# Windowed attention's softmax spread over three engines: shift and scaling on GpSimd, one exponential for two heads, sums on VectorE

### Which function is being tuned?

```python
def window_attention(q, k, v, rel_table, sink):
    ...
    s = jnp.einsum('bnqkgd,bnskd->bnkgqs', qb, kb) * scale + bias
    s = jnp.where(valid[None, :, None, None], s, MASK_VALUE)
    m = jnp.maximum(jnp.max(s, axis=-1, keepdims=True), sk)
    e = jnp.exp(s - m)
    p = e / (jnp.sum(e, axis=-1, keepdims=True) + jnp.exp(sk - m))
    o = jnp.einsum('bnkgqs,bnskd->bnqkgd', p.astype(v.dtype), vb)
...
def reference(...):
    ...
    oa = global_attention(qa, ka, va) * jax.nn.silu(ga)
    ob = window_attention(qb, kb, vb, rel_table, sink_b[l]) * jax.nn.silu(gb)
    y = jnp.concatenate([oa, ob], axis=-1) @ w_out[l]
    x = x + gate[:, None, :] * rms_norm(y, g_post[l])
```

### What was edited?

GpSimd subtracts each head's maximum from its scores (in place, one operation for each head), and scales each head by itself instead of four at once. ScalarE exponentiates two heads in one operation without a bias and without a sum, at every second pair. VectorE sums two heads in one reduction two pairs after that exponential stands in its list. The reciprocal comes at the end of pairs 2 and 6 of a group, the scaling in the pairs after those (3 and 7), ahead of the shift of that pair's head.

```diff
@@ GpSimd's list of work
-            for n in range(NT):
-                for hb in range(2):
-                    pool_b_norm(e, n, hb)
...
+            for m in range(nM + 4):
+                q = (m - 7) // 4
+                if m >= 7 and m % 4 == 3:
+                    pool_b_norm(e, q // 2, q % 2)
+                if m < nM:
+                    pool_b_shift(e, m // 8, m % 8)
+                if m >= 7 and m % 4 == 3:
+                    pool_late_loads(e, q // 2, q % 2)
...
-            e.tensor_tensor(out=P4[hb][:, :, jsl], in0=s4[hb][:, :, jsl], in1=den[:, i0:i0 + 4].unsqueeze(2).broadcast_to([128, 4, 128 * (c1 - c0)]),
-                            op=ALU.mult).then_inc(s_bn, 1)
+            for h in range(4):
+                e.tensor_scalar(out=P4[hb][:, h, jsl], in0=s4[hb][:, h, jsl], scalar1=den[:, i0 + h:i0 + h + 1], scalar2=1.0,
+                                op0=ALU.mult, op1=ALU.mult).then_inc(s_bn, 1)
+
+        def pool_b_shift(e, n, h):
+            c0, c1 = keys(n)
+            t = s4[h // 4][:, h % 4, 128 * c0:128 * c1]
+            e.wait_ge(s_ttr, 8 * n + h + 1)
+            e.tensor_scalar(out=t, in0=t, scalar1=-1.0, scalar2=nm[:, 8 * n + h:8 * n + h + 1], op0=ALU.mult, op1=ALU.add).then_inc(s_bsh, 1)
@@ ScalarE
-                if 1 <= m <= nM:
-                    act_b_exp(e, (m - 1) // 8, (m - 1) % 8)
+                if m >= 2 and m % 2 == 0:
+                    act_b_exp(e, (m - 2) // 2)
...
-            e.wait_ge(s_ttr, 8 * n + h + 1)
-            e.activation(out=t, in_=t, func=AF.Exp, scale=-1.0, bias=nm[:, 8 * n + h:8 * n + h + 1], accum_out=den[:, 8 * n + h:8 * n + h + 1]).then_inc(s_bex, 1)
...
+            n, j = p // 4, p % 4
+            c0, c1 = keys(n)
+            t = s4[j // 2][:, 2 * (j % 2):2 * (j % 2) + 2, 128 * c0:128 * c1]
+            e.wait_ge(s_bsh, 2 * p + 2)
+            e.activation(out=t, in_=t, func=AF.Exp).then_inc(s_bex, 1)
@@ VectorE
                 if m < nM:
                     dve_b_scores(e, G, k8)
+                if m >= 4 and m % 2 == 0 and m < nM + 3:
+                    dve_b_sum(e, (m - 4) // 2)
...
-                if m >= 2 and m - 2 < nM and (m - 2) % 4 == 3:
-                    dve_b_den(e, (m - 2) // 8, ((m - 2) % 8) // 4)
+                if m >= 6 and m % 4 == 2 and m < nM + 3:
+                    dve_b_den(e, (m - 6) // 8, (m - 6) // 4 % 2)
...
             if n >= 1 and h % 4 == 0:
-                e.wait_ge(s_bn, 2 * (n - 1) + hb + 1)
+                e.wait_ge(s_bn, 4 * (2 * (n - 1) + hb) + 4)
...
+        def dve_b_sum(e, p):
+            n, j = p // 4, p % 4
+            c0, c1 = keys(n)
+            e.wait_ge(s_bex, p + 1)
+            e.tensor_reduce(out=den[:, 2 * p:2 * p + 2], in_=s4[j // 2][:, 2 * (j % 2):2 * (j % 2) + 2, 128 * c0:128 * c1], axis=AX.X, op=ALU.add).then_inc(s_bsm, 1)
```

More of the change, by code:

```diff
@@ L260, in build_program @@
         s_bden, s_br, s_bn, s_bpv, s_bo = sem("s_bden"), sem("s_br"), sem("s_bn"), sem("s_bpv"), sem("s_bo")
-        s_bp0 = sem("s_bp0")
+        s_bp0, s_bsh, s_bsm = sem("s_bp0"), sem("s_bsh"), sem("s_bsm")
         s_y, s_ysq, s_yln, s_yrstd, s_yt, s_yadd = sem("s_y"), sem("s_ysq"), sem("s_yln"), sem("s_yrstd"), sem("s_yt"), sem("s_yadd")
@@ L362, in sp_program @@
                 for hb in range(2):
-                    e.wait_ge(s_bn, 2 * n + hb + 1)
+                    e.wait_ge(s_bn, 4 * (2 * n + hb) + 4)
                     if n == 0:
@@ new lines, in pool_late_loads @@
+        def pool_late_loads(e, n, hb):
+            if n >= 13 and n < 15:
+                for ch in (4 * (n - 13) + 2 * hb, 4 * (n - 13) + 2 * hb + 1):
+                    if ch == 4:
+                        e.wait_ge(s_g2, 2)
+                    e.dma_start(out=woslot[SLOT_WO[ch]], in_=wout_v[:, ch, :]).then_inc(d_wo[ch], 16)
+            if n == 4 and hb == 1:
+                e.wait_ge(s_f, number[("ga", 0, 3)] + 1)
+                e.dma_start(out=wslot[SLOT_GA[3]], in_=wcol_v[8]).then_inc(d_slot[SLOT_GA[3]], 16)
+            if n == 11 and hb == 1:
+                e.wait_ge(s_f, number[("qb", 3, 3)] + 1)
+                e.dma_start(out=wgate, in_=wada_v[4]).then_inc(d_wgate, 16)
+            if n == 12 and hb == 1:
+                e.wait_ge(s_f, number[("gb", 3, 3)] + 1)
+                e.wait_ge(s_g1, 1)
+                e.dma_start(out=wgate, in_=wada_v[5]).then_inc(d_wgate, 16)
@@ L886, in act_tanh, with act_b_exp @@
             e.activation(out=etmp[g % 2], in_=xg[g % 2], func=AF.Tanh, scale=0.5).then_inc(s_tanh, 1)
-        def act_b_exp(e, n, h):
+        def act_b_exp(e, p):
+            n, j = p // 4, p % 4
             c0, c1 = keys(n)
-            jsl = slice(128 * c0, 128 * c1)
-            t = s4[h // 4][:, h % 4, jsl]
-            e.wait_ge(s_ttr, 8 * n + h + 1)
-            e.activation(out=t, in_=t, func=AF.Exp, scale=-1.0, bias=nm[:, 8 * n + h:8 * n + h + 1], accum_out=den[:, 8 * n + h:8 * n + h + 1]).then_inc(s_bex, 1)
-            if h % 4 == 3:
-                i0 = 8 * n + h - 3
-                e.wait_ge(s_bts, 2 * n + h // 4 + 1)
+            t = s4[j // 2][:, 2 * (j % 2):2 * (j % 2) + 2, 128 * c0:128 * c1]
+            e.wait_ge(s_bsh, 2 * p + 2)
+            e.activation(out=t, in_=t, func=AF.Exp).then_inc(s_bex, 1)
+            if j % 2 == 1:
+                i0 = 8 * n + 4 * (j // 2)
+                e.wait_ge(s_bts, p // 2 + 1)
                 e.activation(out=es[:, i0:i0 + 4], in_=es[:, i0:i0 + 4], func=AF.Exp).then_inc(s_bes, 1)
@@ L1132, in dve_b_den @@
             k = 2 * n + hb
-            e.wait_ge(s_bex, 4 * k + 4)
+            e.wait_ge(s_bsm, 2 * k + 2)
             e.wait_ge(s_bes, k + 1)
```

### What does the profiler show before the change?

The page is one execution under the profiler, slowest core; times in us unless marked ns, Lnnn a source line. Parts: engine busy times, 40 slices in busy tenths (PEclk is TensorE's granted clock), DMA queues, the critical chain, the costliest instruction groups (busy, mean ns, idle before and its releaser), DMA issues.

```text
span 547.9 us, 12767 instructions; the slowest of 8 cores (542.2 to 547.9 us)
## 1 busy us (share of the span) xinstructions
PE 445.5 (81%) x4102; PEld 222.5 (41%) x4102; DVE 296.8 (54%) x660; ACT 413.8 (76%) x738; POOL 161.0 (29%) x108
## 2 busy tenths in 40 slices
PE   1047399788889898898898898898898979899994
PEld 0033165344334444444444444444444434444441
DVE  1346477774035645556546556546556544356876
ACT  1113956244599999999999999999999979953442
POOL 5002797457002222322422322322321423220000
PEclk9999789899889999999999999999999987799998
DMA  6999678442701121221231221131226565999983
GB/s 162 328 323 347 216 192 189 135 131 56 138 1 31 32 57 31 46 45 30 50 59 30 43 48 31 31 59 31 38 49 110 93 83 73 113 164 337 336 317 153
DMA packets 74291, 64.86 MB, mean 118 GB/s; under 512 B 54114, under 2 KB 65138, under 8 KB 73076
## 3 DMA queue, kind: packets, MB, share of 16 engines
q1 hardware_dynamic: 68788, 50.58, 34.2%
q0 software_dynamic: 5440, 13.47, 13.4%
HBM read 48.12 MB, written 10.50 MB: 107 GB/s over the span
## 4 chain that ended last, share of the span: by engine, by line
PE 36%; ACT 18%; DMA 16%; issue 16%; POOL 6%; DVE 5%; SPq 2%; ACTq 0%; DVEq 0%; POOLq 0%
ACT big L879 12%; PE psum L770 10%; PE psum L657 6%; DMA big<-big 6%; DMA big<-w_ada 6%; PE psum L672 5%; ACT big L893 5%; PE psum L716 5%; DMA scr<-row 4%; PE psum L639 2%; PE psum L603 2%; PE psum L744 2%; DVE big L1123 2%; POOL big L498 2%; POOL big L474 1%
## 5 line engine op out<-in xcount | busy, mean ns | idle before, releaser
L879 ACT ACTIVATE big<-psum 128x1024 bf16<-128x1024 f32 x256 | 267.8, 1182 | 7.5 <-PE psum L658 7.4
L498 POOL TENSOR_TENSOR big<-big 128x1536 bf16<-128x1536 f32 (+1 forms) x32 | 84.7, 2648 | 221.6 <-DVE big L1137 221.6
L1123 DVE CUSTOM_DVE_ANT_0 big<-psum,big 128x384 f32<-128x384 f32 (+1 forms) x128 | 76.7, 599 | 112.9 <-PE psum L744 112.1
L657 PE MATMUL psum<-big 64*128 64x512 bf16 x256 | 97.9, 391 | 37.3 <-ACT big L879 30.0
L658 PE MATMUL psum<-big 64*128 64x512 bf16 x256 | 100.0, 399 | 0.0
L893 ACT ACTIVATE big<-big 128x384 f32<-128x384 f32 (+1 forms) x128 | 98.8, 772 | 0.4 <-DVE big L1123 0.4
L716 PE MATMUL psum<-big 128*128 128x512 bf16 x352 | 92.9, 387 | 0.0
L672 PE MATMUL psum<-big 128*128 128x65 bf16 x2048 | 87.7, 196 | 0.3 <-ACT big L879 0.2
L672 PEld LDWEIGHTS psum<-big 128*128 128x128 bf16 x2048 | 72.1, 99 | 38.2 <-issue 37.9
L657 PEld LDWEIGHTS psum<-big 64*128 64x128 bf16 x256 | 23.0, 93 | 120.6 <-issue 120.0
L770 PE MATMUL psum<-big 128*128 128x512 bf16 x256 | 55.7, 379 | 0.4 <-issue 0.4
(11 more groups left out here) (113 smaller groups left out, 514.8 us busy)
## 6 DMA issues: line engine op xcount, KB each, us to landing
big<-x SPq DMA_DIRECT2D x28, 512.0 KB, 10.7
big<-w_ada SPq DMA_DIRECT2D x4, 2048.0 KB, 22.5
out<-big SPq DMA_DIRECT2D x15, 512.0 KB, 5.7
big<-w_col POOLq DMA_DIRECT2D x13, 256.0 KB, 8.6
big<-big SPq DMA_DIRECT2D x80, 32.0 KB, 3.8
big<-w_q SPq DMA_DIRECT2D x2, 1024.0 KB, 18.9
big<-x POOLq DMA_DIRECT2D x4, 512.0 KB, 7.5
scr<-row POOLq DMA_DIRECT2D x1, 2048.0 KB, 24.3
```

The lines of the kernel that those rows point to most:

```text
L498: e.tensor_tensor(out=P4[hb][:, :, jsl], in0=s4[hb][:, :, jsl], in1=den[:, i0:i0 + 4].unsqueeze(2).broadcast_to([128, 4, 128 * (c1 - c0)]) ...
L657: e.matmul(bank(sL), QKA[lo, 4, ksl], QKA[lo, hp, qsl], start=True, stop=True)
L879: e.activation(out=PT[i % 4], in_=psum[:, sL:sL + 2, :], func=AF.Exp, scale=0.125).then_inc(s_exp, 1)
L1123: e.tensor_tensor_reduce(out=s4[hb][:, h % 4, jsl], in0=bank(7)[:, 0:128 * (c1 - c0)], in1=BT[:, h, jsl], scale=-0.125, scalar=nsink[:, h: ...
```

### How fast was the old version?

| | |
|---|---|
| time, median of 3 runs (lowest to highest) | 550.53 us (548.82 to 553.61) |
| the profiled execution: its time, span of its slowest core | 549.82 us, 547.9 us |
| spans of the 8 cores | 542.2 to 547.9 us |
| TensorE matmul busy | 445.5 us (81%) |
| ScalarE busy | 413.8 us (76%) |
| VectorE busy | 296.8 us (54%) |
| GpSimd busy | 161.0 us (29%) |
| chain that ended last: TensorE, ScalarE, DMA, issue | 36%, 18%, 16%, 16% |

### What was expected?

The prediction took ScalarE, full where attention A and B run together, as the bound. Waits of 3.05 us a group against 2.0 saved, times 16 groups, lose 17 us, some absorbed at the ends: 563 us, range 541 to 582.

### What happened to the run time?

Run time went up by 8.5%.

The changed kernel takes 599.79 us (median of 4 runs, 596.0 to 601.59), against 552.07 us for the kernel before on the same occasions: a ratio of 1.0849, 95% interval 1.0768 to 1.0929. It is 8.5% slower. The forecast was slower, 563 us, at most 582. One run of the last experiment's kernel took 615.03 us, with the four cores of one die at a granted clock of 0.81 to 0.83 where the others had 0.93 or more, and is left out of its median.

What follows compares the result with a forecast made beforehand.

Steps and rivals of the forecast that it cites:

- ScalarE sets the pace: Where attention A and B run together, ScalarE is busy 50.00 of 50 us, TensorE 44.38.
- a late exponential holds A: ScalarE runs in order, so a late exponential of B holds the next ones of A.
- the waits: ScalarE waiting for GpSimd's shift: 1.9 + 0.7 + 0.45 = 3.05 us a group.
- GpSimd's cost of one head: One head on GpSimd about 0.45 us, by 1.12 us for 1024 elements; four heads of scaling 1.8 us.
- the 5.7 forecast: Scaling and pair 7's shift done 5.7 us after pair 6's scores began; ScalarE wants that shift after 3.8.
- The short wait of 0.45 us: Away from pairs 2 and 6, the shift, 1.25 us after scores began, can miss a slot at 0.8 once.
- the saving: On ScalarE, two heads' exponentials cost 0.7 us instead of 1.2: 0.5 saved in two pairs, 2 a group.
- The balance: Per group of eight pairs, 3.05 us of waits against 2.0 saved: 1 us lost, times 16 groups.
- the load of VectorE's sums: VectorE gains a sum of 0.95 us in two pairs, estimated from 0.62 for 384 elements; fits by average.

Runs made afterwards that it cites:

- the last experiment's kernel: The changed kernel without the second load of gate weights (1 MB, issued by GpSimd in pair 3 of group 13): 592.6 us, ratio 1.0788 to the kernel before.

### Why the direction was right and the size too small

**The main cause.** ScalarE takes B's exponential in order, between the exponentials of A, and the new chain ahead of it (scores, sum, reciprocal, four scalings and the shift) ends later than its place in the list comes up. ScalarE waited 60.5 to 64.6 us for the shift on each core, and with it A's exponentials and TensorE. With the same work and only the exponential placed one pair later those waits fell to about 4 us and the kernel took 550.92 us, the time of the kernel before (ratio 0.9999), in place of 599.79.

**Right: ScalarE sets the pace, and a late exponential holds A.** The forecast set the waits at 3.05 us a group of eight pairs (1.9 after pair 6, 0.7 after pair 2, 0.45 once elsewhere), against 2.0 saved. The long waits came where it put them, after pairs 2 and 6, and the short ones at the places without a scaling.

**Too small: the waits.** They were 3.6 us a group by the list of waits, and ScalarE was idle 4.1 us a group in all ((200 - 164.47) us over the 69 pairs in 200 us, times 8), 0.4 of it for TensorE. The step that failed is GpSimd's cost of one head: 0.45 us had been taken in proportion from 1.12 us for 1,024 elements, and it was 0.585 us for 384; 256 elements took 0.47. From these two sizes one can estimate a part of about 0.25 us that each operation pays whatever its length. So four scalings and a shift took 2.8 us instead of 2.25. After pair 2 the chain was 5.3 us long (293.59 to 298.87) instead of 4.5, and the wait 1.46 us there, 1.13 in the mean of twelve groups, instead of 0.7. After pair 6 the same error stayed hidden, by luck: VectorE needed 2.4 or 3.0 us from the scores to the reciprocal, where the forecast had 3.4, so the chain was 5.6 or 6.2 us long, close to the 5.7 forecast; ScalarE came 4.1 us after the scores in the mean instead of 3.8, with a tanh of 0.5 us in between that the forecast left out; and the wait was 1.7 us in the mean instead of 1.9. The short wait of 0.45 us was expected once a group; the two places for it had 0.75 us a group together.

The Trainium skill, "GPSIMD Engine Reference", section 4.1, has one-input elementwise work on GpSimd at roughly line rate. The trace agrees for the slope: 0.88 ns for each element between 256 and 384, where VectorE's sums took 1.24 (0.95 us for 768). The fixed part is what such a ratio leaves out.

**Too large: the saving.** This is the second term that was mis-sized. The exponential of two heads occupied 0.75 us, close to the 0.7 forecast. But ScalarE's busy time fell from 2.56 us a pair to 2.38 (164.47 us over 69 pairs), 1.4 us a group and not 2.0. Part of it is overlap: two exponentials of A in a row are 1.94 us long and cost 1.81 when the next instruction follows at once; before a wait the last tenth isn't hidden, and there are three or four such places in a group. The balance is 4.1 - 1.4 = 2.7 us a group, where the forecast had 1.05: waits 1.05 us too short and a saving 0.6 too large. Times 16 groups that is 43 us instead of 17; the exponentials of A took 34 to 51 us longer, core by core.

**Not in the sum: the slowest core.** The forecast reckoned with one core, and the metric takes the slowest. The spans, 542.2 to 547.9 us before, are 582.5 to 597.5 after. On the slowest core TensorE waited 9.7 us for one transpose that took 20.2 us to land, beside a load of gate weights; ScalarE was held 8.2 us by it. Without that load the long wait did not appear and the kernel took 592.6 us, a difference that doesn't clear its interval, so what held the transpose is not shown. TensorE's granted clock, 1.00 on all cores from 200 to 400 us before, was 0.96 to 0.98 there; what that cost is not shown either.

**Not the cause: the load of VectorE's sums.** They took 0.95 us each, as estimated. With the shift alone undone and the sums kept, the kernel took 553.41 us, 0.5% above the kernel before. The Trainium skill, "VectorE: DVE Perf Modes", section "The perf-mode tier table", lists tensor_reduce with its slowest mode only. The trace agrees in so far as the sum was no faster than other work there: 768 float32 elements took 0.95 us, 0.8 elements for each ns, and a pass over 512 took 0.68 us, 0.75. VectorE had the time for it: it was busy 37.76 of 50 us without the shift, and ScalarE 49.89. As a link the sum did count, for it stands in the chain ahead of the reciprocal, 0.95 us long in the 5.6 after pair 6.

**Why the saving did not show even without the waits.** With the exponential one pair later the middle of the stage ran at 2.45 us a pair instead of 2.56, and the kernel as a whole was no faster. TensorE's waits for B's transposed weights near the end, 5.6 to 18.0 us a core, stand where the gain went. The transposes there landed in 6.2 to 12.3 us (one in 17.2), no slower than the 8.0 to 12.3 us of the kernel before; but TensorE wanted them 7.6 us after the scaling in the mean instead of 10.5, as the scaling comes one pair later. That this is the whole of it was not tried.

### What carries over to other kernels?

Work that is moved off the busiest engine must still come back in time for that engine's list: write down when each link of the new chain ends and when the in-order engine will reach the instruction that needs it, with each operation's fixed cost in it. If the sum doesn't close, move the consumer one step later before moving the work anywhere else; here one step was worth the whole 8.5%. Then look at what stands behind the chain: the transposes after the scaling had lost the room in which they used to land. Where an engine alternates between old and new pieces, the new piece that feeds the bottleneck goes first (here that gave back half of the loss), and whoever waits for the old one is then the next to look at.

### What did the runs show of the hardware?

TensorE's granted clock, 1.00 on all cores from 200 to 400 us before, was 0.96 to 0.98 there in the changed kernel; a value between the two levels of 1.2 and 2.4 GHz is a mean over the stretch. Windows of that kernel, core 1:

```profile
345.50:357.00 11.50, 9.67 (x99) 4.53 (x96) 7.03 (x17) 10.19 (x13) 2.72 (x5) 0.85 0.24 36
357.00:368.50 11.50, 8.83 (x78) 3.87 (x76) 6.81 (x17) 7.93 (x11) 4.04 (x8) 0.85 0.18 36
368.50:380.00 11.50, 9.07 (x106) 4.59 (x104) 7.25 (x17) 9.88 (x13) 4.63 (x9) 1.00 0.19 36
```

In the second stretch, at 0.85, TensorE got through 78 matmuls and ScalarE through 7.93 us of work; in the next, at 1.00, 106 and 9.88; but the first, at 0.85 too, had 99 and 10.19. Six such stretches of this core lie at 0.85 between 184 and 438 us, with 8.7 us of ScalarE's work in the mean, against 9.8 in the nineteen at 1.00 between 161 and 449. ScalarE's longest wait up to 430 us, 2.66 us, lies in the second stretch (359.38). Not all cores are alike: core 0 held 1.00 from 200 to 350 us in the same execution. With the exponential one pair later the clock was 1.00 from 200 to 400 us again, on all eight cores. So the lower clock goes together with the waits; whether the waits brought it down, and how much of the missing work is the clock's, no run tried.

The accumulated sum of an exponential was dearer than it looked: two heads of 128x384 occupied ScalarE 1.20 us with it and 1.01 us without.

On GpSimd, scaling four heads of 128x384 one by one, each with one input and one number for each partition, took 2.26 us; all four in one operation, with the reciprocals as a second input, took 2.75 us.
